# Gate and up projections as seven block products over all tokens, in a hybrid mLSTM/NSA decoder step

### Which function is being tuned?

```python
def swiglu(h, w_in, w_out):
    gate, up = jnp.split(h @ w_in, 2, axis=-1)
    return (jax.nn.silu(gate) * up) @ w_out
...
    x = x + y @ w_o            # y: the merged mixers, gm_a * (h_a @ w_a) + gm_b * (o_b @ w_b)
    x = x + swiglu(rmsnorm(x, g_ffn), w_ffn_in, w_ffn_out)
```

### Which lines change?

`stage_merge` and `stage_ffn` become one stage.

- Gate and up of one feature tile, with the two halves of k, form a 2x2 block matrix; the two halves of k and the two token halves form another. Their product is made from seven block products (p1 to p7, four k tiles and 528 columns each; a half-k block against a combination of token halves) rather than eight, in two PSUM bank pairs, with intermediate sums kept by ScalarE and added by VectorE.
- The four weight sums of a tile are made by VectorE (by GpSimd for the first tile), the token combinations once, after the output projection, as h and l parts that stay in SBUF (seven columns per cell). The row scale 1/rms is applied after the products.
- The activations go to a DRAM copy and come back raw into SBUF as mixed columns come free; ScalarE and VectorE split each again for every group of output tiles in the down projection, into a ring of two. The down groups are 4 and 4 output tiles in the first token half, 3, 3 and 2 in the second; one granule is one k tile of a group.
- A@w_a and B@w_b take four pieces of 264 columns in place of three of 352; the output projection runs over one token half and then the other, two pieces of 264 each, and loads its weights twice.

The core of the diff:

```diff
--- before.py
+++ after.py
@@ -2529,88 +2529,254 @@
...
-def stage_merge(k):
...
+class Back:
...
+    ORDER = ("p1", "p5", "p6", "p3", "p7", "p2", "p4")
+    MIX = {"p1": 0, "p5": 1, "p6": 2, "p3": 5, "p7": 3, "p2": 4, "p4": 6}
+    SUMS = {"p5": 0, "p6": 1, "p3": 2, "p7": 3}
...
+        granules, loads, slots = [], [], []
+        for f in range(FT):
+            loads.append(("in", f, 2))
+            granules += [("in", f, i, None, len(loads) - 1) for i in range(7)]
...
+        self.n_in, self.n_slots = len(granules), len(slots)
+        for hf, groups in enumerate((((0, 1, 2, 3), (4, 5, 6, 7)), ((0, 1, 2), (3, 4, 5), (6, 7)))):
+            for grp in groups:
+                for kt in range(FT):
+                    if kt % 4 == 0:
+                        loads.append(("out", (grp, kt), 1))
+                    granules.append(("out", hf, grp, kt, len(loads) - 1))
...
+    def weight_sum(self, eng, f, i):
+        KB, KD_, load = self.KB, 2 * self.KB, f
+        raw, s = self.f_raw[load % self.FRAW], self.sums
+        a11, a12, a21, a22 = raw[:, 0, 0:KB], raw[:, 0, KB:KD_], raw[:, 1, 0:KB], raw[:, 1, KB:KD_]
+        if i == 0:
+            eng.wait_ge(self.s_fraw[load % self.FRAW], self.load_full[load])
+        if f:
+            eng.wait_ge(self.s_fl, self.low(f - 1, ("p5", "p6", "p3", "p7")[i]))
+        if i in (1, 2):
+            eng.wait_ge(self.s_sum[f > 0], 4 * max(f - 1, 0) + i)
+        out, a, b, op = ((s[0], a21, a22, ALU.add), (s[1], s[0][:], a11, ALU.subtract), (s[2], a12, s[1][:], ALU.subtract),
+                         (s[3], a11, a21, ALU.subtract))[i]
+        eng.tensor_tensor(out[:], a, b, op).then_inc(self.s_sum[f > 0], 1)
...
+            def store(f, c):
+                sp.wait_ge(m.s_act, 2 * f + (2 - c))
+                sp.dma_start(m.act_copy[:, f, :, c, :].rearrange("h p n -> p h n"), m.rows[:, c]).then_inc(m.s_stored, 16)
...
+            def act_load(n):
+                hf, a, b, name, c = m.act_groups[n]
...
+                sp.wait_ge(m.s_stored, 32 * min(b, FT) if hf == 0 else 32 * FT)
+                for kt in range(a, b):
+                    sp.dma_start(m.mix[c + kt - a][:, m.MIX[name]], m.act_copy[hf, kt]).then_inc(m.s_ain[n], 16)
...
+            def weighted(po):
...
+                dst = m.mix[c][:, 0:4:3, 1, :] if f < KB else m.mix[c][:, 4:6, 1, :]
+                col = k.c_norm_ffn + f
+                act.activation(dst, m.two(m.half(k.x1[:, f, :], hf)), ACT.Copy, scale=k.cols[:, col:col + 1])\
+                   .then_inc(m.s_gm, 1)
...
+            def mixed_high(n, hf, kt, rows):
+                c = m.cell(hf, kt)
+                act.wait_ge(m.s_mix, n + 1)
+                act.copy(m.mix_r[c][:, rows, 0, :], m.mix[c][:, rows, 1, :]).then_inc(m.s_mixh, 1)
...
+            def granule_high(g):
+                if g >= NG_:
+                    return
+                m.wait_weights(act, g)
+                if g < NSLOT:
+                    act.wait_ge(m.s_used, min(NBK, NBK - 2 + g))
+                else:
+                    act.wait_ge(m.s_fused, m.granule_done[g - NSLOT])
+                nt = m.n_tiles(g)
...
+            def act_high(a):
...
+                src, group = m.act_column(hf, kt)
+                act.wait_ge(m.s_ain[group], 16 * (m.act_groups[group][2] - m.act_groups[group][1]))
+                act.wait_ge(m.s_fused, m.granule_done[NIN + a - 2] if a >= 2 else m.slot_at[LAST, "p3", 1])
+                act.copy(m.a_ring[a % 2][0], src).then_inc(m.s_ah, 1)
...
+            def keep(f, name, hs):
+                act.wait_ge(m.s_fused, m.slot_at[f, name, hs[-1]])
...
+                act.copy(m.kept["u2" if name == "p6" else name][:, h, :], ps[:, bank + h.start:bank + h.stop, 0:HC])\
+                   .then_inc(m.s_keep, 1)
...
+            def mix_first(hf, kt):
+                rows = m.mix[m.cell(hf, kt)][:, :, 1, :]
+                dve.wait_ge(m.s_gm, KD * hf + 2 * kt + 1)
+                return dve.tensor_tensor(rows[:, 1], rows[:, 3], rows[:, 0], ALU.subtract)
+            def mix_rest(hf, kt):
+                rows = m.mix[m.cell(hf, kt)][:, :, 1, :]
+                dve.wait_ge(m.s_gm, KD * hf + 2 * kt + 2)
+                link(dve.tensor_tensor(rows[:, 2], rows[:, 5], rows[:, 1], ALU.subtract))
+                dve.tensor_tensor(rows[:, 3], rows[:, 5], rows[:, 3], ALU.subtract)
+                dve.tensor_tensor(rows[:, 6], rows[:, 4], rows[:, 2], ALU.subtract).then_inc(m.s_mix, 1)
...
+            def act_lower(a):
...
+                h, l = m.a_ring[a % 2]
+                dve.tensor_tensor(l, m.act_column(hf, kt)[0], h.bitcast(F32), ALU.subtract).then_inc(m.s_al, 1)
...
+            for s, (f, i, hs) in enumerate(m.slots):
...
+                if i == 0 and f:
+                    multiply(f - 1, 0)
+                if i == 4:
...
+                    if f:
+                        dve.wait_ge(m.s_stored, 32 * f)
+                    dve.tensor_tensor(m.rows[:, 1], Y, m.kept["u2"][:], ALU.add).then_inc(m.s_add, 1)
+                    if f:
...
+                    else:
...
+                if i == 5:
...
+                    dve.tensor_tensor(m.kept["p5"][:], X, m.kept["p5"][:], ALU.add).then_inc(m.s_add, 1)
...
+                if i == 6:
+                    dve.wait_ge(m.s_fused, s)
+                    dve.tensor_tensor(m.rows[:, 0], Y, m.kept["p1"][:], ALU.add).then_inc(m.s_add, 1)
+                    scale_gate(f, 0)
+                if g:
+                    granule_low(g + AHEAD)
+                if i < 4 and f < LAST:
+                    m.weight_sum(dve, f + 1, i)
+                if i == 6:
+                    scale_silu(f, 1)
+                    multiply(f, 1)
+                    scale_silu(f, 0)
...
+            for g in range(NIN, NG_):
+                _, hf, grp, kt, _ = m.granules[g]
+                d = g - D0
+                granule_low(g + AHEAD)
+                act_lower(g - NIN + 2)
...
+                    for j, fo in enumerate(grp):
+                        if j < len(grp) - 1:
+                            n_dn += 1
+                            dve.wait_ge(m.s_dn, n_dn)
+                        else:
+                            dve.wait_ge(m.s_fused, m.granule_done[g])
+                        x = m.two(m.half(k.x1[:, fo, :], hf))
+                        dve.tensor_tensor(x, x, m.pair(2 * j), ALU.add).then_inc(m.s_x2, 1)
...
+            for po in range(2 * KD):
+                hf, f = po // KD, m.tiles[po % KD]
+                first_bank = 2 * (po % 2)
+                pieces = [(first_bank + c, slice(c * HC, (c + 1) * HC)) for c in range(2)]
+                for part in range(2):
...
+                    for kt in range(KB):
+                        if po % KD == 0:
+                            pe.wait_ge(m.s_xl, MH + HG + KD * hf + part * KB + kt + 1)
+                        i = m.split_slot(n)
+                        mm = split_product(pe, ps, m.w_h[i], m.w_l[i], kt, m.y_h[hf], m.y_l[hf],
+                                           part * KB + kt, pieces, part == 0 and kt == 0, part == 1 and kt == KB - 1)
+                    mm.then_inc(m.s_used, 1)
...
+                        for t in range(5):
+                            r = P if t < 4 else 16
+                            mm = pe.transpose(ps[:, 4 + t // 4, t % 4 * P:t % 4 * P + r], m.x_rows[0:r, po % 2, t, :],
+                                              k.ident[0:r, 0:r])
...
+            for s, (f, i, hs) in enumerate(m.slots):
+                g, name = 7 * f + i, m.ORDER[i]
+                w_h, w_l = m.f_h[g % NSLOT], m.f_l[g % NSLOT]
+                bank = 4 * (f % 2) + 2 * int(name in ("p5", "p3", "p2"))
+                pe.wait_ge(m.s_fl, g + 1)
...
                 else:
-                    c = (src == "up") * DFF + f * P
...
+                fresh = name in ("p1", "p5", "p2")
+                for kt in range(KB):
+                    for j in range(3):
+                        w, part = (w_l if j == 0 else w_h), int(j == 1)
+                        for h in hs:
+                            mm = pe.matmul(ps[:, bank + h, 0:HC], w[:, kt, :],
+                                           m.mix_r[m.cell(h, kt)][:, m.MIX[name], part, :],
+                                           start=(fresh and kt == 0 and j == 0), stop=(kt == KB - 1 and j == 2),
+                                           skip_group_check=not fresh)
...
+            def down(g, js):
...
+                h, l = m.a_ring[(g - NIN) % 2]
+                pe.wait_ge(m.s_fl, g + 1)
+                pe.wait_ge(m.s_al, g - NIN + 1)
+                for j in js:
+                    for n3, (w, x) in enumerate(((m.f_l, h), (m.f_h, l), (m.f_h, h))):
+                        for c in range(2):
+                            mm = pe.matmul(ps[:, 2 * j + c, 0:HC], w[g % NSLOT][:, j, :], x[:, c, :],
+                                           start=(kt == 0 and n3 == 0), stop=(kt == FT - 1 and n3 == 2))
+                    if kt == FT - 1 and j < len(grp) - 1:
```

(9 more changed lines are left out.)

### What did one profiled run look like?

How to read it: one execution, slowest core, us unless ns; L and a number is a source line. 1 busy time by engine, 2 the same in 40 slices (tenths; PEclk the granted TensorE clock), 3 DMA queues, 4 the chain that set the end, 5 groups by cost and what they waited for, 6 DMA issues and landing times. The chain is left out here.

```text
span 2172.1 us, 33307 instructions
## 1 busy us (share of the span) xinstructions
PE 2005.7 (92%) x13868; PEld 1860.8 (86%) x13868; DVE 1042.6 (48%) x1753; ACT 770.1 (35%) x1464; POOL 527.8 (24%) x440
## 2 busy tenths in 40 slices
PE   6999999976888868988899999899999999999997
PEld 5999999865666654655899989899999999999997
DVE  6988763466888873323332243533333223322222
ACT  4333333455776751222322223322222234432212
POOL 2545322204654661322011112111111001111000
PEclk8999999986999988999999999999999999999998
DMA  6455531101000016443533332233223333333232
GB/s 207 124 187 164 166 122 39 40 6 40 1 1 20 1 39 224 140 150 112 175 83 93 88 94 64 79 91 94 88 86 97 91 98 101 101 102 93 84 92 63
DMA packets 258148, 203.12 MB, mean 94 GB/s; under 512 B 20342, under 2 KB 237276, under 8 KB 252687
## 3 DMA queue, kind: packets, MB, share of 16 engines
q1 hardware_dynamic: 246399, 150.92, 23.6%
q0 software_dynamic: 6144, 39.46, 5.3%
q10 hardware_dynamic: 5456, 10.62, 1.5%
HBM read 178.59 MB, written 26.54 MB: 94 GB/s over the span
## 5 line engine op out<-in xcount | busy, mean ns | idle before, releaser
L3033 DVE TENSOR_TENSOR ffn_w_l<-ffn_raw,ffn_w_h 128x1024 fp32r<-128x1024 f32 (+1 forms) x136 | 163.9, 1205 | 274.1 <-ACT ffn_w_h L2966 273.8
L98 PE MATMUL banks<-h_h,ffn_w_l 128*128 128x264 f32 x1408 | 287.2, 285 | 5.5 <-DVE ffn_w_l L3033 5.5
L98 PE MATMUL banks<-h_h,ffn_w_h 128*128 128x264 f32 x1408 | 288.2, 286 | 0.0
L98 PE MATMUL banks<-h_l,ffn_w_h 128*128 128x264 f32 x1408 | 287.2, 285 | 0.0
L2966 ACT CAST ffn_w_h<-ffn_raw 128x1024 fp32r<-128x1024 f32 (+1 forms) x136 | 138.6, 1021 | 331.7 <-PE banks L98 330.6
L98 PEld LDWEIGHTS banks<-h_h,ffn_w_l 128*128 128x128 f32 x1408 | 220.4, 189 | 6.0 <-DVE ffn_w_l L3033 5.8
L98 PEld LDWEIGHTS banks<-h_h,ffn_w_h 128*128 128x128 f32 x1408 | 219.4, 189 | 0.0
L98 PEld LDWEIGHTS banks<-h_l,ffn_w_h 128*128 128x128 f32 x1408 | 218.7, 189 | 0.0
L2954 POOL TENSOR_TENSOR act_l_rest<-ffn_act,act_h 128x528 fp32r<-128x528 f32 x38 | 71.7, 1886 | 375.7 <-ACT act_h L2974 375.7
L89 PE MATMUL banks<-fm_hT_h,fm_w_l 128*128 128x352 f32 x648 | 147.7, 336 | 0.8 <-DVE hT_l L918 0.8
L680 POOL TENSOR_TENSOR fm_w_l<-fm_raw,fm_w_h 128x512 fp32r<-128x512 f32 x54 | 93.6, 1734 | 222.0 <-ACT fm_w_h L754 221.9
(11 more groups left out here) (526 smaller groups left out, 4295.1 us busy)
## 6 DMA issues: line engine op xcount, KB each, us to landing
ffn_raw<-in_w_ffn_in_dram SPq DMA_DIRECT2D x88, 512.0 KB, 3.7
ffn_raw<-in_w_ffn_out_dram SPq DMA_DIRECT2D x32, 512.0 KB, 3.9
fm_raw<-in_w_in_dram SPq DMA_DIRECT2D x44, 256.0 KB, 3.0
early_w_raw<-in_w_in_dram SPq DMA_DIRECT2D x32, 256.0 KB, 3.0
merge_raw<-in_w_in_dram SPq DMA_DIRECT2D x32, 256.0 KB, 2.8
ffn_raw<-in_w_ffn_out_dram SPq DMA_DIRECT2D x16, 384.0 KB, 3.4
hT_copy<-fm_hT_h SPq DMA_DIRECT2D x4, 1056.0 KB, 5.2
hT_copy<-hT_l SPq DMA_DIRECT2D x4, 1056.0 KB, 5.3
```

The source lines that it names most:

```text
L98: mm = pe.matmul(out[:, bank, 0:cols.stop - cols.start], w[:, kt, :], x[:, cols], start=(first and n == 0), stop=(last and n == 2))
L3033: dve.tensor_tensor(w_l[n % NSPLIT][:, 0:m, :], raw[n % NRAW][:, 0:m, :], w_h[n % NSPLIT][:, 0:m, :].bitcast(F32), ALU.subtract).then_inc( ...
```

### How long did it take before?

| | |
|---|---|
| median of 3 runs | 2168.68 us (2165.65 to 2172.2) |
| profiled execution: span | 2172.1 us (2172.2 us measured) |
| mean granted TensorE clock | 0.962 of full speed |
| TensorE busy | 2005.7 us (92%) |
| VectorE / ScalarE / GpSimd busy | 1042.6 / 770.1 / 527.8 us (48% / 35% / 24%) |
| DMA | 203.12 MB, mean 94 GB/s |

### Did it help?

The edit saved 1.1% of the run time.

The changed kernel takes 2150.75 us (median of 4 runs, 2145.29 to 2151.83) against 2169.8 us of the kernel before on the same chip: ratio 0.9894, 95% interval [0.9867, 0.992]. That is 19 us faster by the medians and 23 by the ratio, where 53 were forecast, and above the range of 2096 to 2136 us.

A forecast was written before the change was run, and what follows sets the result against it. The prediction took TensorE to bound the kernel where the change acts. Its terms summed as -64 - 5 + 4 + 10 + 2 = -53 us, giving 2115 us, range 2096 to 2136.

The forecast's parts named there:

- the +12 us for the down projection: Down projection: +10 us for group changes and the entry, +2 us for granules of two output tiles.
- The seven products: Gate and up: seven block products of eight remove 528 matmuls of 121.5 ns, -64 us, all on the path.
- VectorE's added sums and low parts: Gate and up: about 15 us of added VectorE work in a 20.4 us tile, each product with a slot's slack.
- The group changes: Down projection: new group waits for the last activation split and an addition, about 2 us, four changes and entry, +10 us.
- The two-tile granules: Down projection: granules of 12 matmuls (1.5 us) run level with the activation split, +2 us.
- The switch into the feed-forward: Output projection to first gate tile: first token half's products hide most of a 7 us loss, -5 us.
- The merge and output projection: Merge and output projection: narrower pieces cost their fixed part more often, +4 us, an estimate.
- The rival for the slow side: Down projection: two-deep activation ring paces all 110 granules at 3.2 us, not 2.3; +96 us, about 2210 us; slower 0.04.

### Why was the prediction wrong by its size and right in its mechanism?

**The cause of the outcome.** Seven block products took 64 us off TensorE's path, and the reshaped down projection gave most of it back in stops: matmuls that need 256.6 us at the steady 121.5 ns took 300.7. Two orders of issue made over half of those 44 us. With later weight loads put ahead of the activation loads of the second token half, and VectorE's additions ahead of an activation split that isn't due yet, the first to the last start of the down matmuls fell from 297.6 to 274.5 us, and the kernel from 0.9894 to 0.9782 of the time before (2127.69 us, beside 2175.89 of the kernel before on that chip).

The two profiled spans differ by 22 us where 53 were forecast, and 25 of the 31 us between lie in the down projection. It lost 37 us to the steady rate beside its 7 us of transposes, where 12 were forecast: 10.5 by an order in the DMA queue, some 16.5 at the four group changes, and by readings of the trace alone 3.4 behind a reciprocal, some 4 in the two-tile granules and 1.9 at the entry. So the term of the forecast that failed is the +12 us for the down projection: it held nothing for the DMA queue, and priced a stop at its length.

**The seven products: right.** The forecast was 528 matmuls x 121.5 ns = -64 us, all on the path. With one product of each tile done twice, gate and up took 63.7 us more, so TensorE does set the pace there. VectorE's added sums and low parts cost nothing there: it was busy 298 us of 458.8, and TensorE's only three waits there were over 10 us after its start.

**No queue in the forecast: the largest miss (10.5 us).** The forecast gave the move of activations through DRAM no price. By the trace, 23 activation loads stood ahead of the third down weight load in SyncE's queue; it was issued at 1848.2 us and ScalarE waited 11.4 us for it, TensorE 8.4. The Trainium skill, page "DMA: Bandwidth & Descriptors", in the part on HWDGE ordering, says that on each SDMA engine descriptors are consumed in ring order. The trace agrees as far as it shows: ScalarE could start on the weights, issued behind those loads, at 1858.7 us, and from 1860 to 1865 the DMA engines moved almost nothing (4 GB/s). With the second token half's activation loads (and one of 4 KB) issued after later weight loads, and nothing else changed, the stretch of the down matmuls shrank by 10.5 us (2142.57 us). So the order was the cause, not the amount to be moved.

**The group changes: mechanism right, size off.** The forecast had the addition behind the activation split, about 2 us at four changes and the entry, 10 us in all. The stops were 2.1 to 2.8 us at the changes and 1.9 at the entry, near the forecast; but around each of the four changes about 4 us of matmuls were lost (3.9 to 4.6), since the granted clock fell to half for a few microseconds. With VectorE's additions issued ahead of the split, and nothing else changed, the down stretch shrank by 15.5 us (2139.76 us) and the clock stayed at 1.00 through the first change. The step that failed was to price a stop by its length alone. The profile before had shown that a stop can cost more: 0.83 of full clock in the 20 us that hold the end of its own 5.5 us wait.

**The two-tile granules: +4 us against +2.** The forecast had the 12 matmuls of a granule of the last group, 1.5 us, level with the split. Eight such granules that started from 2116.7 to 2128.2 us followed each other every 1.64 us, where 12 matmuls at the steady rate take 1.46: some 4 us over the 22. What held them was not tried.

**The switch into the feed-forward: wrong by 5 us.** The forecast let the first token half's products hide it. The trace shows stops of 0.4 us (a low weight part), 2.0 (a PSUM bank that the last output addition still used) and 4.2 (ScalarE's copy of the first product, which stood in its queue behind casts of mixed columns and a square). Gate and up lost 9.7 us to the steady rate, about what the kernel before lost at its switch (16.8 us less some 7 of transposes). This was read from the trace and not tried.

**The merge and output projection: +7.3 us against +4, and not for the reason given.** The forecast had narrower pieces pay their fixed part more often. TensorE's matmuls show next to nothing of that: in the merge nine matmuls of 352 columns took 1.45 us in the kernel before, and twelve of 264, the same work, 1.48 in the kernel after. Starts of such groups, before and then after:

```profile
1187.27 0.65 PE L89 MATMUL banks<-aT_h,merge_w_l 128*128 128x352 f32 x3
...
1188.72 0.64 PE L89 MATMUL banks<-aT_h,merge_w_l 128*128 128x352 f32 x3
```

```profile
1187.84 0.65 PE L89 MATMUL banks<-aT_h,merge_w_l 128*128 128x264 f32 x4
...
1189.32 0.64 PE L89 MATMUL banks<-aT_h,merge_w_l 128*128 128x264 f32 x4
```

The waits for low parts of the merged activations aren't it either: 3.2 us in the kernel after and 3.0 in the kernel before. New are waits of 1.9 us for low parts of the output weights and of 0.9 us for the row sums. Where the rest comes from stays open.

**A reciprocal that was not counted.** The reciprocal over 528 columns took 3.44 us of VectorE in the middle of the second half's down granules; TensorE stopped for 1.95 us and then ran at half clock, so that 56 matmuls and not 84 passed in ten microseconds, 3.4 us lost. With both orders changed the waits for an activation split behind the reciprocal and at the entry, 1.9 us each, are the longest left. A kernel without the reciprocal there was not run.

**The rival for the slow side: did not come.** The ring of two activation columns, it was feared, might pace all 110 down granules at 3.2 us. VectorE's split took 0.71 us and ScalarE's cast 0.63, and between changes four-tile granules ran at the steady rate (85 matmuls in 10 us, the windows' ends counted in). Only the two-tile granules came out over it.

### What carries over to other kernels?

When a change frees the engine that sets the pace, price the boundaries of the new stages from the issue order of every queue: what stands ahead of the first thing each stage needs, in the DMA queue and in the elementwise engines, and whether it is due that soon. Put work for later behind work for the next step. Where the clock fell behind it, a stop of TensorE of two microseconds cost four here, and its length didn't tell whether the clock would fall: a forecast should carry both prices.

### What was not expected of the hardware?

Stops of about 2 us sufficed for the lower clock in some places and not in others. In the kernel after, TensorE ran on at half clock for 3 to 4 us, matmuls 0.22 us apart and not 0.12, after 2.13 us (first group change) and 1.95 us (reciprocal); after 1.92 us (entry to down) and 2.02 us (the second stop in gate and up) it went on at full clock. Nor does the place decide it. The same 1.92 us stop at the entry was followed by full clock in three of the five profiled executions of the changed kernel and its edits, and by half clock in the two in which VectorE's additions are issued ahead of the split, though the code ahead of that stop is the same. The ten microseconds about it, in the kernel after and then in the one with both orders changed:

```profile
1829.00:1839.00 10.00, 7.93 (x64) 7.57 (x63) 6.13 (x11) 3.67 (x7) 0.00 (x0) 1.00 0.69 231
```

```profile
1829.00:1839.00 10.00, 8.04 (x51) 7.88 (x52) 4.78 (x8) 2.36 (x5) 0.00 (x0) 0.83 0.67 226
```

What decides whether a stop of this length costs the clock, no run here settles. The Trainium skill, page "TensorE: Matmul & The Clock Gate", in its part on what is actually happening, has two levels, 1.2 and 2.4 GHz; the distances here, 0.22 and 0.12 us, come near that ratio.
